# First stage of a two-layer decoder trunk: weight transfers after the tokens, norm sums inside the projection units, one convolution tap on ScalarE, bias rows one at a time

## The diff under test

- CONV is written anew. A unit's matmuls can hold the norm sums of the next tile between its second and third group; squares, root and scalings of a tile are placed in parts among the units of the tile before.
- The norm sums of the first norm take 8 matmuls over the 8 squares; the pair addition on VectorE is gone there.
- The tap j = 2 is a scaled copy on ScalarE; VectorE does the other two taps.
- The bias rows are made one at a time, each behind one of the units from chunk 2 on. The matmul reads a head's column as a broadcast instead of a table that VectorE spread out; each row is stored by itself, through 4 buffers.
- Weight pieces 3 to 5 are issued once all planes of tile 0 have landed, and pieces 6 and on once tile 1 has landed. Token tiles 1 to 4 come in two halves.
- The transfers of the bias tables and caches (TB, KCT, VAS) are issued two weight pieces later. The cache copies in DRAM are issued behind the bias rows.

```diff
@@ -120,14 +120,35 @@
 
 
 
-CONV = [("square", 0), ("sum", 0), ("consts", 0), ("square", 1), ("unit", (0, 0)), ("unit", (1, 0)), ("sum", 1),
-        ("square", 2), ("unit", (0, 1)), ("sum", 2), ("unit", (1, 1)),
-        ("square", 3), ("unit", (0, 2)), ("sum", 3), ("unit", (1, 2)),
-        ("square", 4), ("unit", (0, 3)), ("sum", 4), ("unit", (1, 3)),
-        ("unit", (0, 4)), ("unit", (1, 4)), ("prep", 0)]
+CONV = [("square", 0, 0, 8), ("sum", 0), ("root", 0), ("scale", 0, 0, 8),
+        ("unit", 0, 0, None), ("square", 1, 0, 4), ("taps", 0, 0), ("square", 1, 4, 8),
+        ("unit", 1, 0, 1), ("root", 1), ("scale", 1, 0, 8), ("taps", 1, 0), ("square", 2, 0, 8)]
+for _t in range(1, NTL):
+    _next = _t + 1 if _t < NTL - 1 else None
+    CONV.append(("unit", 0, _t, _next))
+    if _next:
+        CONV += [("root", _next), ("scale", _next, 0, 4)]
+    CONV.append(("taps", 0, _t))
+    if _t < NTL - 2:
+        CONV.append(("square", _t + 2, 0, 4))
+    CONV.append(("unit", 1, _t, None))
+    if _next:
+        CONV.append(("scale", _next, 4, 8))
+    CONV.append(("taps", 1, _t))
+    if _t < NTL - 2:
+        CONV.append(("square", _t + 2, 4, 8))
+    if _t == 1:
+        CONV.append(("consts",))
+    if _t == 2:
+        CONV.append(("prep",))
+_row = 0
 for _m in range(2, NCH):
-    CONV += [("unit", (_m, _si)) for _si in range(NTL)]
-CONV_UNITS = [a for what, a in CONV if what == "unit"]
+    for _t in range(NTL):
+        CONV += [("unit", _m, _t, None), ("taps", _m, _t)]
+        if _row < 16:
+            CONV.append(("row", _row))
+            _row += 1
+CONV_UNITS = [(step[1], step[2]) for step in CONV if step[0] == "unit"]
 
 
 PIECES = []
...
@@ -310,9 +331,8 @@
 
     KST = U32[:, 0:4, :].rearrange("p a b -> p (a b)")[:, 0:256].rearrange("p (a b) -> p a b", b=128)
     VST = U32[:, 4:8, :].rearrange("p a b -> p (a b)")[:, 0:256].rearrange("p (a b) -> p a b", b=128)
-    EBC = mk("EBC", [2, 16, 128], BF16, "S", 13472)
-    REP = mk("REP", [8, 384], F32, "S", 21664)
-    OHB = mk("OHB", [384], BF16, "S", 33952)
+    REP = mk("REP", [4, 384], F32, "V", 0)
+    OHB = mk("OHB", [384], BF16, "V", 6144)
     YST = mk("YST", [2, NCH, 448], F32, "H", 0)
 
     ps = nc.alloc_psum_tensor("ps", [128, 8, 512], F32)
...
@@ -320,7 +340,7 @@
 
 
     def x_ready(ni, m, ti):
-        return {0: ("x%d" % ti,) if ti else ("x0_%d" % m,), 1: ("cout_add", m, ti), 2: ("down_add", 0, 2, m, ti),
+        return {0: ("x%d_%d" % (ti, m // 4 if ti else m),), 1: ("cout_add", m, ti), 2: ("down_add", 0, 2, m, ti),
                 3: ("o_add", m, ti), 4: ("down_add", 1, 2, m, ti)}[ni]
 
     NORM_TILES = {0: T_in, 1: A_x, 2: A_x, 3: A_o, 4: A_q}
@@ -334,6 +354,17 @@
 
     def sq(ni):
         return (SQO, SQO2) if ni == 3 else (SQ, SQ2)
+
+    def tap_parts(m, ti):
+
+        c0, c1 = T_in[ti]
+        z0, zt1 = max(c0, 2), min(c1, C_S0)
+        vt = CONV_UNITS.index((m, ti)) % 2
+        parts = [(VT[:, vt, 0:zt1 - z0], [UB[:, m % 2, z0 - 2 + j:zt1 - 2 + j] for j in range(3)])]
+        if c1 > C_S0:
+            parts.append((VT[:, vt, zt1 - z0:zt1 - z0 + 64].rearrange("p (b t) -> p b t", t=4),
+                          [US[:, m % 2, :, j:j + 4] for j in range(3)]))
+        return parts
 
 
     def tensor_program(e):
@@ -363,7 +394,7 @@
             b = take(("root", ni, ti) if ni == 3 else ("norm_out", ni, ti, NCH - 1))
             bank["norm", ni, ti] = b
             pe.wait_ge(*at("ones"))
-            if (ni, ti) == (4, NTL - 1):
+            if ni == 0 or (ni, ti) == (4, NTL - 1):
 
                 for k in range(NCH):
                     pe.wait_ge(*at("square", ni, ti, k))
@@ -374,18 +405,20 @@
                     mm = e.matmul(ps[:, b, 0:n], lhsT=ONES[:, :], rhs=sq(ni)[1][:, k, 0:n], start=k == 0, stop=k == 3)
             mm.then_inc(*done("square_sum", ni, ti))
 
-        def bias_rows():
-            for hq in range(16):
-                b = take(("bias_row", hq))
-                bank["bias", hq] = b
-                pe.wait_ge(*at("constp", 1))
-                pe.wait_ge(*at("bias_bc", 0, hq // 4))
-                e.matmul(ps[:, b, 0:384], lhsT=EBC[:, 0, hq, :], rhs=OHB[:, :], start=True, stop=False)
-                pe.wait_ge(*at("bias_bc", 1, hq // 4))
-                e.matmul(ps[:, b, 0:384], lhsT=EBC[:, 1, hq, :], rhs=OHB[:, :], start=False,
-                         stop=True).then_inc(*done("bias_ps", hq))
-
-        def conv_in(m, ti):
+        def bias_row(hq):
+            b = take(("bias_row", hq))
+            bank["bias", hq] = b
+            pe.wait_ge(*at("constp", 1))
+            pe.wait_ge(*at("rel_lo"))
+
+            v = hq // 4
+            head = 8 * (v // 2) + 2 * (hq % 4) + v % 2
+            for part in (EHI, ELO):
+                mm = e.matmul(ps[:, b, 0:384], lhsT=part[:, head:head + 1].to_broadcast([128, 128]), rhs=OHB[:, :],
+                              start=part is EHI, stop=part is ELO)
+            mm.then_inc(*done("bias_ps", hq))
+
+        def conv_in(m, ti, inside):
             c0, c1 = T_in[ti]
             n = c1 - c0
             b3 = [take(("c_copy", m, ti)), take(("u", m, ti)), take(("gated", m, ti))]
@@ -397,6 +430,8 @@
                     mm = e.matmul(ps[:, b3[which], 0:n], lhsT=w[:, k, :], rhs=H[:, k, c0:c1],
                                   start=k == 0, stop=k == NCH - 1)
                 mm.then_inc(*done("cin_ps", m, ti, which))
+                if which == 1 and inside is not None:
+                    norm_sums(0, inside)
 
         def project_add(kind, ready, src, tiles, key, npl, ti, ms, ws, between=None):
 
...
@@ -641,7 +676,7 @@
             n = c1 - c0
             no = NORM_NO[ni, ti]
             if no:
-                act.wait_ge(*at("square_pair", *NORM_AT[no - 1]))
+                act.wait_ge(*at("square_sum" if no <= NTL else "square_pair", *NORM_AT[no - 1]))
             for k in ks:
                 act.wait_ge(*at(*x_ready(ni, k, ti)))
                 e.activation(out=sq(ni)[0][:, k, 0:n], in_=X[:, k, c0:c1],
@@ -701,32 +736,42 @@
                                  in_=ps[64 * p:64 * p + 64, b, c1 - c0:c1 - c0 + 64], func=AF.Copy)
             e.activation(out=SB[:, m, c0:c1], in_=ps[:, b, 0:c1 - c0], func=AF.Copy).then_inc(*done("q_even", t, m))
 
-        for what, a in CONV:
+        for what, *a in CONV:
             if what == "square":
-                norm_square(0, a)
-            elif what == "sum":
-                norm_root(0, a)
+                norm_square(0, a[0], range(a[1], a[2]))
+            elif what == "root":
+                norm_root(0, *a)
             elif what == "consts":
                 act.wait_ge(*at("const", 4))
                 e.activation(out=ESN[0:1, :], in_=SNK[0:1, :], func=AF.Exp).then_inc(*done("exp_sink"))
             elif what == "unit":
-                m, ti = a
+                m, ti, _ = a
                 c0, c1 = T_in[ti]
                 n = c1 - c0
-                no = CONV_UNITS.index(a)
+                no = CONV_UNITS.index((m, ti))
                 if no >= 2:
                     act.wait_ge(*at("u", *CONV_UNITS[no - 2]))
                 act.wait_ge(*at("cin_ps", m, ti, 0))
                 e.activation(out=CSB[:, no % 2, 0:n], in_=ps[:, bank["cin", m, ti][0], 0:n],
                              func=AF.Copy).then_inc(*done("c_copy", m, ti))
+            elif what == "taps":
+                m, ti = a
+                no = CONV_UNITS.index((m, ti))
+                if no >= 2:
+                    act.wait_ge(*at("gated", *CONV_UNITS[no - 2]))
+                act.wait_ge(*at("u", m, ti))
+                for out, shifted in tap_parts(m, ti):
+                    i = e.activation(out=out, in_=shifted[2], func=AF.Copy, scale=CW[:, 16 + m:17 + m])
+                i.then_inc(*done("tap", m, ti))
             elif what == "prep":
                 e.activation(out=EF[:, :], in_=RELT[:, :], func=AF.Copy, scale=8.0).then_inc(*done("rel8"))
-                for hq in range(16):
-                    if hq == 8:
-                        act.wait_ge(*at("bscr", 0))
-                    act.wait_ge(*at("bias_ps", hq))
-                    e.activation(out=REP[:, hq % 8, :], in_=ps[:, bank["bias", hq], 0:384],
-                                 func=AF.Exp, scale=0.125).then_inc(*done("bias_row", hq))
+            elif what == "row":
+                hq, = a
+                if hq >= 4:
+                    act.wait_ge(*at("bscr%d" % (hq % 4), hq - 4))
+                act.wait_ge(*at("bias_ps", hq))
+                e.activation(out=REP[:, hq % 4, :], in_=ps[:, bank["bias", hq], 0:384],
+                             func=AF.Exp, scale=0.125).then_inc(*done("bias_row", hq))
         tile_norms(1)
         ffn(0, (1, NTL - 1), 2)
         for ti, (c0, c1) in enumerate(A_x):
@@ -876,37 +921,22 @@
 
             c0, c1 = T_in[ti]
             z0 = max(c0, 2)
-            zt1 = min(c1, C_S0)
-            nt = zt1 - z0
             vt = CONV_UNITS.index((m, ti)) % 2
```

(85 more changed lines are left out.)

## What the kernel has to compute

```python
def rms_norm(x, g):
    return x * rsqrt(mean(x * x) + EPS) * g

def conv_mixer(h, prev, w_conv_in, conv_w, w_conv_out):
    b, c, xi = split(h @ w_conv_in, 3)            # 1024 -> 3 x 1024
    u = c * xi
    up = concat([prev, u])                        # two earlier rows ahead of u
    v = conv_w[0] * up[0:T] + conv_w[1] * up[1:T + 1] + conv_w[2] * up[2:T + 2]
    return (b * v) @ w_conv_out, up[-2:]

# later, in attention: logits = q . k * scale + rel_table[t5_bucket(dist)]
```

## Where the time went without the edit

| what | value |
|---|---|
| time, median of 3 runs (lowest to highest) | 1563.01 us (1559.43 to 1564.45) |
| the profiled execution: its own time | 1561.91 us |
| the profiled execution: span of the slowest core (all cores) | 1560.4 us (1554.7 to 1560.4) |
| TensorE matmul busy | 1464.9 us, 94% of the span |
| VectorE busy | 684.1 us, 44% |
| ScalarE busy | 404.1 us, 26% |
| GpSimd busy | 147.9 us, 9% |
| chain of waits that ended last: TensorE, VectorE, transfers, ScalarE | 88%, 4%, 2%, 2% of the span |

### One profiled run, no edit

The page is one execution under the profiler, slowest core; times in us unless marked ns, Lnnn a source line. Parts: engine busy times, 40 slices in busy tenths (PEclk is TensorE's granted clock), DMA queues, the critical chain, the costliest instruction groups (busy, mean ns, idle before and its releaser), DMA issues.

```text
span 1560.4 us, 23097 instructions; the slowest of 8 cores (1554.7 to 1560.4 us)
## 1 busy us (share of the span) xinstructions
PE 1464.9 (94%) x8190; PEld 757.9 (49%) x8190; DVE 684.1 (44%) x1214; ACT 404.1 (26%) x723; POOL 147.9 (9%) x277
## 2 busy tenths in 40 slices
PE   1879999989999999999998999978999999999996
PEld 0334554545555555555554544444555555555553
DVE  1775666652233223412268456764224222422257
ACT  2421111331100110011143477763110111011143
POOL 1000001010000000000001222221000000000000
PEclk9999999999999999999999999998999999999998
DMA  9543216532222213222203798975223222322224
GB/s 200 147 71 72 36 26 55 49 57 39 30 38 34 41 25 43 36 33 36 41 1 55 116 132 127 126 109 73 30 34 46 35 39 35 42 36 33 41 61 176
DMA packets 64000, 95.97 MB, mean 62 GB/s; under 512 B 17010, under 2 KB 33906, under 8 KB 63858
## 3 DMA queue, kind: packets, MB, share of 16 engines
q0 software_dynamic: 47744, 70.96, 33.2%
q1 hardware_dynamic: 16146, 23.54, 5.1%
HBM read 153.16 MB, written 14.30 MB: 107 GB/s over the span
## 4 chain that ended last, share of the span: by engine, by line
PE 88%; DVE 4%; issue 2%; DMA 2%; ACT 2%; SPq 1%; DVEq 0%; ACTq 0%; POOLq 0%
PE ps L432 42%; PE ps L412 23%; PE ps L397 11%; PE ps L506 6%; DVE H L796 1%; DMA X<-xT 1%; PE ps L568 1%; PE ps L374 1%; PE ps L533 1%; PE ps L573 1%; DMA WR<-wp 1%; SPq L1085 1%; PE ps L488 1%; DVE YST L796 1%; PE ps L479 0%
## 5 line engine op out<-in xcount | busy, mean ns | idle before, releaser
L432 PE MATMUL ps<-H,WR 128*128 128x448 bf16 (+1 forms) x3520 | 656.2, 348 | 8.2 <-DVE H L796 7.7
L432 PEld LDWEIGHTS ps<-H,WR 128*128 128x128 bf16 x3520 | 341.3, 97 | 321.9 <-issue 16.9
L412 PE MATMUL ps<-SB,WR 128*128 128x448 bf16 (+1 forms) x2080 | 389.0, 348 | 2.2 <-DMA WR<-wp 2.2
L841 DVE TENSOR_TENSOR SB<-SG,ps 128x448 bf16<-128x448 f32 (+1 forms) x220 | 133.8, 608 | 510.8 <-PE ps L432 508.9
L677 ACT ACTIVATE SG<-ps 128x448 f32<-128x448 f32 (+1 forms) x220 | 117.2, 533 | 722.9 <-PE ps L432 722.9
L412 PEld LDWEIGHTS ps<-SB,WR 128*128 128x128 bf16 x2080 | 201.2, 97 | 187.1 <-issue 4.6
L1074 POOL DMA_DIRECT2D WR<-wp x266 | 140.7, 530 | 1320.3 <-PE ps L432 616.0
L827 DVE TENSOR_TENSOR X<-X,ps 128x448 f32<-128x448 f32 (+1 forms) x280 | 167.2, 609 | 165.8 <-PE ps L412 165.4
L397 PE MATMUL ps<-H,WR 128*128 128x448 bf16 (+1 forms) x960 | 194.1, 361 | 13.9 <-DVE H L796 7.1
L397 PEld LDWEIGHTS ps<-H,WR 128*128 128x128 bf16 x960 | 94.0, 98 | 113.9 <-issue 30.4
L647 ACT ACTIVATE SQ<-X 128x448 bf16<-128x448 f32 (+2 forms) x160 | 84.1, 566 | 138.7 <-DVE X L827 101.2
(11 more groups left out here) (94 smaller groups left out, 509.5 us busy)
## 6 DMA issues: line engine op xcount, KB each, us to landing
WR<-wp POOLq DMA_DIRECT2D x234, 256.0 KB, 5.2
X<-xT SPq DMA_DIRECT2D x4, 1792.0 KB, 25.8
WR<-wp POOLq DMA_DIRECT2D x32, 224.0 KB, 4.3
yT<-YST SPq DMA_DIRECT2D x4, 1792.0 KB, 6.3
Bscr<-REP SPq DMA_DIRECT2D x2, 1536.0 KB, 6.6
X<-xT SPq DMA_DIRECT2D x8, 225.0 KB, 14.1
yT<-YST SPq DMA_DIRECT2D x4, 320.0 KB, 3.5
TB<-Bscr POOLq DMA_DIRECT2D x2, 512.0 KB, 16.3
```

Source lines behind the costliest of these rows:

```text
L412: mm = e.matmul(ps[:, b, 0:n], lhsT=w[:, k, :], rhs=src[:, k, c0:c1], start=k == 0, stop=k == npl - 1)
L432: mm = e.matmul(ps[:, b, 0:n], lhsT=w[:, k, :], rhs=H[:, k, c0:c1], start=k == 0, stop=k == NCH - 1)
L841: e.tensor_tensor(out=SB[:, jj, c0:c1], in0=SG[:, SG_NO[l, j, ti] % 3, 0:n], in1=ps[:, bank["up", l, j, ti], 0:n], op=ALU.mult).then_inc(* ...
```

## A guess before measuring

TensorE was taken to set the end nearly throughout, with losses up to about 260 us where it isn't saturated. Terms: 12 + 3 + 13 - 3 + 2 = 27 us, so 1536 us, range 1526 to 1547.

## On the chip

The edit saved 1.7% of the run time.

The changed kernel takes 0.9831 of the time of before, 95% interval [0.9816, 0.9845]. From 1563.01 us that is 1536.6 us, 26.4 us less; its undisturbed executions took 1534.85 to 1536.62 us. The forecast was 1536 us. (In the other three of its six executions TensorE ran at a lower granted clock on some or all cores of one die; they are left out.)

The account below looks back on a forecast made before the run.

Parts of the forecast that it names:

- the start: First token tile's wait for X planes: holding back five of eight weight pieces and dropping a pair addition gains 12 us.
- the paired tiles: Five tiles with two units each, paced by VectorE: about 2.0 us less VectorE work a tile, counted as 3 us in all.
- the bias rows: Between paired units and the next units: 18 us shrink to some 5 us of row matmuls, gaining 13 us.
- the output projection: The 2.20 us wait in the output projection should go, counted as 2 us gained.
- the late transfers: Bias tables and caches sit behind two FFN weight pieces, so the third piece lands late: 3 us lost.
- way to a slower kernel: First tile's planes no sooner, paired units gain nothing, 16.54 us GpSimd stall falls fully on TensorE: 1565 us; slower 0.02.

## Review

### Why the prediction was right

The prediction was 1536 us, and the kernel took 1536.6 us by its ratio. The main cause of the measured 26.4 us is that TensorE no longer stands idle at two places of the first stage: the gap in which the bias table was made (14.7 us gained with that part alone), and the wait for the first token tile (7.6 us lost again when the weights are not held back). That the sum came out within 1 us is in part luck. Read from the two profiled executions and averaged over the 8 cores, the start gave 10.2 us where 12 were counted, the paired tiles 1.0 where 3 were, the bias rows 15.2 where 13 were, the output projection 2.3 where 2 were, and the late transfers cost 0.2 where 3 were counted. Four of the five terms were off by 2 to 3 us, and the errors cancelled.

Two readings of the kernel before rest on these lines (core 5): the scalings of two paired tiles, with no wait in front of them, and the waits in the gap, where TensorE waits for the table that VectorE spreads out, and ScalarE's ninth row waits for a store.

```profile
77.10 4.82 DVE L796 SCALAR_TENSOR_TENSOR H<-X,GA,ps 128x448 bf16<-128x448 f32 x8
...
89.76 4.82 DVE L796 SCALAR_TENSOR_TENSOR H<-X,GA,ps 128x448 bf16<-128x448 f32 x8
...
106.31 0.48 PE L383 MATMUL ps<-OHB,EBC 128*128 128x384 bf16 x1 [3.67 <-DVE EBC L933]
107.66 0.48 PE L385 MATMUL ps<-OHB,EBC 128*128 128x384 bf16 x1 [0.86 <-DVE EBC L933]
...
119.17 3.17 ACT L728 ACTIVATE REP<-ps 128x384 f32<-128x384 f32 x8 [6.31 <-DMA Bscr<-REP]
```

In the changed kernel VectorE waits for the norm's root ahead of a tile's scalings (core 0):

```profile
63.73 2.46 DVE L841 SCALAR_TENSOR_TENSOR H<-X,GA,ps 128x448 bf16<-128x448 f32 x4 [1.23 <-ACT ps L695]
...
76.21 2.46 DVE L841 SCALAR_TENSOR_TENSOR H<-X,GA,ps 128x448 bf16<-128x448 f32 x4 [1.78 <-ACT ps L695]
```

- The bias rows. The prediction said that the 18 us between the paired units and the next ones shrink to 5 us of matmuls: 13 us. With this part alone the kernel before gained 14.7 us. The gap of 18.0 us went whole (102.65 to 120.68 us before): 10.4 us of it were the waits of 3.67, 0.86 and 5.86 us, the rest the row matmuls themselves. The units with rows among them took only 2.8 us longer, though 16 rows of two matmuls at 0.16 us are 5.1 us. The prediction left out that the units behind the gap had themselves lost about 2.4 us before: 30 units at 4.54 us are 136.2 us, and they took 138.6.
- The start. The prediction said that the first tile lands 10 to 12 us sooner, and counted 12 with the dropped pair addition. The last of the tile's eight squares started 7.7 us sooner (at 22.66 instead of 30.33 us on core 0). The path from there to the first unit is 2.3 us shorter (3.52 instead of 5.84 us), since the sums follow each square and no pair addition waits for all eight. So the first unit started 10.0 us earlier on this core, and 10.2 us on average. Without the held weights the kernel was 7.6 us slower, and its first unit started at 32.4 us on average over the cores, against 24.4 and 24.7 us in two kernels on the same chip that hold them back. The term was overstated by some 2 us; this is no more than executions differ by, since the first unit started 1.9 us sooner (34.3 instead of 36.2 us on average) with the rows alone spread, which touches nothing ahead of it. Three weight pieces are still issued beside the tile; what they cost was not tried. The Trainium skill, page DMA: Bandwidth & Descriptors, section Queues, rings and completion order, says that an engine takes packets from its queues in turn. The trace agrees in that fewer pieces beside the tile let it land faster: its eight squares started within 14.7 us before, with eight pieces under way (15.61 to 30.33 us on core 0), and within 8.0 us after (14.62 to 22.66 us).
- The paired tiles. This step failed. The prediction took VectorE, busy 13.74 of 15 us, for the pace, subtracted 2.0 us of its work a tile, and counted 3 us for five tiles. For the kernel before that reading was right: VectorE's scalings of two tiles lie 12.66 us apart (77.10 to 89.76 us on core 5), and in between it waits for no other engine. What failed is that VectorE would go on setting the pace. In the changed kernel it waits 1.2 to 1.8 us a tile for the norm's root. A tile's period went from 12.66 us only to 12.48 us. What sets it now is a loop through queues that are served in order: second matmul group, eight sums, root, four scalings, the taps and the gated value of that unit, the other unit's product, four more scalings, next tile. Work taken from VectorE outside that loop saves nothing: with the tap of both units put back on VectorE the period grew by 0.56 us to 13.04 us, the price of one tap and not of two. Eight sum matmuls stand in the loop (1.68 us), where four took 0.92 us. With all eight scalings ahead of the taps the period was 12.13 us; with the squares, too, ahead of the second tap 10.61 and then 11.88. So VectorE's work is the floor behind the loop, and not the pace of the changed kernel. Seven cores took 64.9 to 65.5 us for the ten paired units, after 65.4 to 67.4 us before; the eighth took 68.0 us, as 12 of its matmuls took 5.29 us at a granted clock of 0.52, near the lower of its two levels, behind single matmuls that each waited 0.24 us (44 to 50 us).
- The transfers behind two FFN weights. The prediction charged 3 us for late weights. The queue stall was there (14.54 us), but TensorE waited for FFN weights on two cores alone, 0.7 us each, and the FFN's first part took 0.2 us longer on average, 1.2 us at the most: the first two pieces cover a chunk's five tiles, and TensorE stands 3.52 us at the last of these for a norm anyway.
- The wait in the output projection. It was counted as 2 us gained, and that stage became 2.3 us shorter on average: seven of the cores no longer wait for its weights, and on the eighth the wait fell from 1.53 to 0.71 us. On core 5 the wait had before also been followed by a stretch of slow matmuls (9.33 us for 40, which took 7.73 us elsewhere).

Of the way to a slower kernel that the prediction named (planes no sooner, nothing from the paired units, the queue stall in full) only the middle part came near: the paired units gave 1.0 us.

### What to carry to other kernels

Where one engine sets the end, look for the stretches in which it is idle, and make the work that stands there fit between its other instructions: 16 small rows in one block cost 18 us, and spread among the units under 3 us. Issue first what the first matmul waits for, and let the rest of the transfers wait for it. When work is taken off the engine that sets the pace, ask what sets it next: 2.0 us less on VectorE a tile gave 0.18 us, as the new order closed a loop of waits through TensorE, ScalarE and VectorE. Follow that loop from a matmul of one tile to the same one of the next, and take out steps that it doesn't need.

### What the runs showed of the hardware that was not expected

The units behind the old gap began at a lower granted clock (a mean of 0.70, between its two levels, from 120 to 129 us, and 1.00, the upper level, from there to 140 us): after the 5.86 us in which TensorE stood idle before 120.68 us, the first ScalarE copies of two units lay 5.36 us apart (123.93 to 129.29), the later ones 4.54 us. A gap thus cost more than its length, and filling it gave back about 2.4 us beyond it. The matmul with a broadcast column as its weights cost no more than the one with a table: each is followed by the next one after 0.16 us at full clock.
